# All high weights of a block ahead of its low weights in a three-layer float32 kernel

**Profile.** The page is one execution under the profiler, slowest core; times in us unless marked ns, Lnnn a source line. Parts: engine busy times, 40 slices in busy tenths (PEclk is TensorE's granted clock), DMA queues, the critical chain, the costliest instruction groups (busy, mean ns, idle before and its releaser), DMA issues.

```text
span 2345.3 us, 38634 instructions
## 1 busy us (share of the span) xinstructions
PE 2322.6 (99%) x14328; PEld 2043.4 (87%) x14328; DVE 1574.5 (67%) x1879; ACT 1177.4 (50%) x1563; POOL 133.5 (6%) x102
## 2 busy tenths in 40 slices
PE   9999999999999999999999999999999999999997
PEld 8888898888898888888888888888888888888886
DVE  7678768776768555788665666677655655655666
ACT  5445744466654444557555445544544544544542
POOL 0004012000012000000000000012000000000002
PEclk9999999999999999999999999999999999999999
DMA  7555555544446554455666555655665555655663
GB/s 249 172 171 171 168 168 183 174 162 162 153 158 200 196 188 158 160 186 178 195 188 188 188 188 179 197 188 175 193 197 187 189 190 182 192 191 181 189 194 119
DMA packets 117092, 424.88 MB, mean 181 GB/s; under 512 B 13343, under 2 KB 13623, under 8 KB 116968
## 3 DMA queue, kind: packets, MB, share of 16 engines
q1 hardware_dynamic: 114192, 415.29, 54.4%
q0 software_dynamic: 2112, 7.43, 1.0%
q10 hardware_dynamic: 664, 0.40, 0.1%
HBM read 420.88 MB, written 2.18 MB: 180 GB/s over the span
## 4 chain that ended last, share of the span: by engine, by line
PE 96%; DVE 2%; ACT 1%; issue 1%; DMA 0%; SPq 0%; DVEq 0%; ACTq 0%
PE GP L450 58%; PE GP L455 30%; PE GP L406 1%; PE PT L505 1%; PE GP L408 1%; PE GP L407 1%; PE OP L419 1%; PE LOG L526 1%; DVE WL L1107 1%; ACT WH L767 0%; DMA X<-x_dram 0%; PE LOG L580 0%; PE PT L419 0%; DVE S L1621 0%; DVE G L1173 0%
## 5 line engine op out<-in xcount | busy, mean ns | idle before, releaser
L1107 DVE TENSOR_TENSOR WL<-RAW,WH 128x1024 fp32r<-128x1024 f32 x784 | 976.0, 1255 | 645.8 <-ACT WH L767 642.4
L767 ACT ACTIVATE WH<-RAW 128x1024 fp32r<-128x1024 f32 x784 | 822.5, 1058 | 921.4 <-PE GP L455 864.6
L450 PE MATMUL GP<-H,WH 128*128 128x512 f32 x4064 | 1031.7, 396 | 0.2 <-DVE S L1137 0.2
L450 PEld LDWEIGHTS GP<-H,WH 128*128 128x128 f32 x4064 | 732.0, 189 | 141.8 <-issue 7.3
L455 PEld LDWEIGHTS GP<-H,WL 128*128 128x128 f32 x4064 | 554.6, 190 | 40.2
L455 PE MATMUL GP<-H,WL 128*128 128x256 f32 x4064 | 566.4, 282 | 0.0
L450 PE MATMUL GP<-G,WH 128*128 128x512 f32 x1792 | 448.8, 392 | 0.6 <-ACT WH L767 0.6
L450 PEld LDWEIGHTS GP<-G,WH 128*128 128x128 f32 x1792 | 322.3, 189 | 58.4 <-ACT WH L767 0.8
L455 PEld LDWEIGHTS GP<-G,WL 128*128 128x128 f32 x1792 | 244.5, 190 | 17.5
L455 PE MATMUL GP<-G,WL 128*128 128x256 f32 x1792 | 249.9, 282 | 0.0
L1129 DVE TENSOR_TENSOR S<-GP,LO 128x512 f32<-128x512 f32 (+1 forms) x145 | 99.3, 685 | 13.3 <-ACT LO L783 12.6
(11 more groups left out here) (231 smaller groups left out, 1221.4 us busy)
## 6 DMA issues: line engine op xcount, KB each, us to landing
RAW<-w_dram SPq DMA_DIRECT2D x784, 512.0 KB, 3.5
B<-bias_rows POOLq DMA_DIRECT2D x14, 512.0 KB, 4.7
X<-x_dram SPq DMA_DIRECT2D x4, 512.0 KB, 8.2
y_dram<-S SPq DMA_DIRECT2D x3, 512.0 KB, 2.8
y_dram<-S SPq DMA_DIRECT2D x2, 256.0 KB, 3.1
ONEHOT<-onehot_dram ACTq DMA_DIRECT2D x1, 148.5 KB
small<-small_dram ACTq DMA_DIRECT2D x1, 122.0 KB, 9.4
ident<-const_dram ACTq DMA_DIRECT2D x1, 64.0 KB
```

Source lines behind the costliest of these rows:

```text
L450: pe.matmul(ps[:, n], wh[:, k, n * P:(n + 1) * P], R2[:, k0 + 4 * j + k], start=(j == 0 and k == 0), stop=False, skip_group_check=True)
L767: act.activation(WH[:, slot], RAW[:, slot], ACT.Copy).then_inc(hi_ready, 1)
L1107: dve.tensor_tensor(WL[:, slot], RAW[:, slot], WH[:, slot].bitcast(F32), ALU.subtract)\
```

**Timings so far.**

| what | value |
|---|---|
| time, median of 3 runs (lowest to highest) | 2346.01 us (2344.64 to 2346.08) |
| time of the profiled execution / its span | 2347.12 us / 2345.3 us |
| TensorE busy with matmuls | 2322.6 us, 99% of the span |
| VectorE, ScalarE busy | 1574.5 us (67%), 1177.4 us (50%) |
| loads of weights, from issue to landing | 784 of 512 KB, median 3.5 us |
| granted TensorE clock, mean share of full speed | 0.997 |

**Reference program.**

```python
def even_layer(x, norm_g, w_in, ..., w_out, rel_bias):
    h = rms_norm(x, norm_g) @ w_in
    ...
    return x + jnp.concatenate([py, dy], axis=-1) @ w_out

def odd_layer(x, norm_g, w_in, ..., w_out, rel_bias):
    h = rms_norm(x, norm_g) @ w_in
    ...
    return x + (jax.nn.silu(gate) * o) @ w_out

def second_block(x, ...):
        h = rms_norm_2(x, norm_mix_g[l])
        proj = h @ w_in[l]
        ...
        x = x + (g_a * y_a + g_b * y_b + g_c * y_c) @ w_out[l]
        h = rms_norm_2(x, norm_mlp_g[l])
        x = x + jnp.square(jax.nn.relu(h @ w_mlp_up[l])) @ w_mlp_down[l]
    return rms_norm_2(x, final_g)
```

**Patch.** Where neither a tick nor a wait per slab stands between the slabs of a block, TensorE passes the high weights of all its slabs, then the low weights of all. A new semaphore, highs_used, tells that the high matmuls of a slab have ended; ScalarE waits for it before it writes a high slot, and VectorE now waits for subs_used (low matmuls ended) before it writes a low slot. Elsewhere the order of the matmuls stays, with the new semaphore raised after the last high matmul of a slab.

```diff
-                for j in range(nkt // 4):
-                    ...
-                    slot = take_high()
-                    wh = WH[:, slot].rearrange("p (k n) -> p k n", k=4)
-                    wl = WL[:, slot].rearrange("p (k n) -> p k n", k=4)
-                    for k in range(4):
-                        ...
-                            pe.matmul(ps[:, n], wh[:, k, n * P:(n + 1) * P], R2[:, k0 + 4 * j + k],
-                                      start=(j == 0 and k == 0), stop=False, skip_group_check=True)
-                    take_sub()
-                    for k in range(4):
-                        for n in range(2):
-                            mm = pe.matmul(ps[:, n, 1, :], wl[:, k, n * P:(n + 1) * P], R2[:, k0 + 4 * j + k, 0, :],
-                                           start=False, stop=(4 * j + k == nkt - 1), skip_group_check=True)
-                    mm.then_inc(subs_used, 1)
-                    sub.add()
-                    if tick:
-                        tick(j)
+                for group in [(j,) for j in range(nkt // 4)] if tick or ready or tiles is not None else [range(nkt // 4)]:
+                    for i, j in enumerate(group):
+                        ...
+                        pe.wait_ge(hi_ready, sub.value + i + 1)
+                        wh = WH[:, (sub.base + i) % AHEAD].rearrange("p (k n) -> p k n", k=4)
+                        for k in range(4):
+                            ...
+                                mm = pe.matmul(ps[:, n], wh[:, k, n * P:(n + 1) * P], R2[:, k0 + 4 * j + k],
+                                               start=(j == 0 and k == 0), stop=False, skip_group_check=True)
+                        mm.then_inc(highs_used, 1)
+                    for j in group:
+                        wl = WL[:, take_sub()].rearrange("p (k n) -> p k n", k=4)
+                        for k in range(4):
+                            for n in range(2):
+                                mm = pe.matmul(ps[:, n, 1, :], wl[:, k, n * P:(n + 1) * P],
+                                               R2[:, k0 + 4 * j + k, 0, :], start=False,
+                                               stop=(4 * j + k == nkt - 1), skip_group_check=True)
+                        mm.then_inc(subs_used, 1)
+                        sub.add()
+                        if tick:
+                            tick(j)
...
 # ScalarE, splits
-                        act.wait_ge(subs_used, sub.value - (AHEAD - 1))
+                        act.wait_ge(highs_used, sub.value - (AHEAD - 1))
                     act.activation(WH[:, slot], RAW[:, slot], ACT.Copy).then_inc(hi_ready, 1)
...
 # VectorE, splits
                     dve.wait_ge(hi_ready, sub.value + 1)
+                    if sub.i is not None or sub.base >= AHEAD:
+                        dve.wait_ge(subs_used, sub.value - (AHEAD - 1))
                     dve.tensor_tensor(WL[:, slot], RAW[:, slot], WH[:, slot].bitcast(F32), ALU.subtract)\
                        .then_inc(lo_ready, 1)
```

More of the change, by code:

```diff
@@ L345, in build @@
         hi_ready, lo_ready, subs_used = sem("hi_ready"), sem("lo_ready"), sem("subs_used")
+        highs_used = sem("highs_used")
         psum_free, lo_taken = sem("psum_free"), sem("lo_taken")
@@ L406, in three @@
                 pe.matmul(o, wh, r2[:, 0, :], start=start, stop=False, skip_group_check=True)
[L407 to L413, removed]
+                high = pe.matmul(o, wh, r2[:, 1, :], start=False, stop=False, skip_group_check=True)
+                return high, pe.matmul(o, wl, r2[:, 0, :], start=False, stop=stop, skip_group_check=True)
             def by_halves(o, w, r, start, stop):
@@ L436, in gemm @@
                 ps = halves_of(open_block())
-                for j in range(nkt // 4):
-                    if ready is not None:
-                        done, before, step = ready
-                        pe.wait_ge(done, before + step * (j + 1))
-                    slot = take_high()
-                    wh = WH[:, slot].rearrange("p (k n) -> p k n", k=4)
-                    wl = WL[:, slot].rearrange("p (k n) -> p k n", k=4)
-                    for k in range(4):
-                        if tiles is not None:
-                            pe.wait_ge(hl_ready, tiles + 4 * j + k + 1)
-                        for n in range(2):
-                            pe.matmul(ps[:, n], wh[:, k, n * P:(n + 1) * P], R2[:, k0 + 4 * j + k],
-                                      start=(j == 0 and k == 0), stop=False, skip_group_check=True)
-                    take_sub()
-                    for k in range(4):
-                        for n in range(2):
-                            mm = pe.matmul(ps[:, n, 1, :], wl[:, k, n * P:(n + 1) * P], R2[:, k0 + 4 * j + k, 0, :],
-                                           start=False, stop=(4 * j + k == nkt - 1), skip_group_check=True)
-                    mm.then_inc(subs_used, 1)
-                    sub.add()
-                    if tick:
-                        tick(j)
@@ new lines, in gemm @@
+                for group in [(j,) for j in range(nkt // 4)] if tick or ready or tiles is not None else [range(nkt // 4)]:
+                    for i, j in enumerate(group):
+                        if ready is not None:
+                            done, before, step = ready
+                            pe.wait_ge(done, before + step * (j + 1))
+                        pe.wait_ge(hi_ready, sub.value + i + 1)
+                        wh = WH[:, (sub.base + i) % AHEAD].rearrange("p (k n) -> p k n", k=4)
+                        for k in range(4):
+                            if tiles is not None:
+                                pe.wait_ge(hl_ready, tiles + 4 * j + k + 1)
+                            for n in range(2):
[5 more added lines that the diff above has]
+                        for k in range(4):
+                            for n in range(2):
+                                mm = pe.matmul(ps[:, n, 1, :], wl[:, k, n * P:(n + 1) * P],
[5 more added lines that the diff above has]
+                            tick(j)
@@ L478, in gemm_pair @@
                                 c = slice(m * P, (m + 1) * P)
-                                mm = three(halves[b][:, m], wh[:, k, c], wl[:, k, c], R2[:, kt],
-                                           start=(j == 0 and k == 0 and m % 2 == 0), stop=(j == 7 and k == 1))
+                                high, mm = three(halves[b][:, m], wh[:, k, c], wl[:, k, c], R2[:, kt],
+                                                 start=(j == 0 and k == 0 and m % 2 == 0), stop=(j == 7 and k == 1))
+                        high.then_inc(highs_used, 1)
                         mm.then_inc(subs_used, 1)
@@ L629, in _ @@
                             kt = 4 * half + 2 * g + k
-                            mm = three(ps[:, 2 * g + n], wh[:, g, k, c], wl[:, g, k, c], G2[:, kt],
+                            high, mm = three(ps[:, 2 * g + n], wh[:, g, k, c], wl[:, g, k, c], G2[:, kt],
                                        start=(k == 0 and n == 0), stop=(k == 1))
+                high.then_inc(highs_used, 1)
                 mm.then_inc(subs_used, 1)
@@ L707, in lru_gates @@
                         c = slice((4 * gate + n) * P, (4 * gate + n + 1) * P)
-                        mm = three(gate_sums(gate, n), WH[:, slot, c], WL[:, slot, c], XC2[:, 4 * half + n],
+                        high, mm = three(gate_sums(gate, n), WH[:, slot, c], WL[:, slot, c], XC2[:, 4 * half + n],
                                    start=(n % 2 == 0), stop=True)
+                high.then_inc(highs_used, 1)
                 mm.then_inc(subs_used, 1)
```

**Effect.** The kernel needs nearly the same time, 0.41% less.

The changed kernel takes 2336.19 us (median of 6 runs, 2334.61 to 2338.57), the kernel before 2346.05 us (6 runs). The ratio is 0.9959, with a 95% interval of 0.9949 to 0.9969: faster by about 10 us, 0.4%. The profiled execution took 2334.61 us, its span is 2332.8 us.

What follows compares the result with a forecast made beforehand. TensorE alone was taken to bound the stages changed; from 2346.05 us, about a third of at most 3.5 us (354 x 0.010) was expected to go, giving 2345.0 us, range 2339 to 2350.

Steps and rivals of the forecast that it cites:

- That TensorE alone sets the time in these stages: Where the change acts, a slab takes TensorE 2.79 us, the next follows at once; wide high matmuls waited only 0.2 us.
- That going from high to low and back costs nothing visible, 10 ns at most: Between high and low matmuls: 354 changes each way disappear, at most 10 ns a pair, 3.5 us, about a third expected.
- That the other engines have slack and their earlier slots bring nothing: Next block's low parts done near 13.4 us, needed from 18.5; high slots free earlier; weights needed a block later.
- The way to be slower: VectorE's low parts and loads bunch, TensorE waits 0.5 us in each of 134 groups: 67 us, 2413 us; chance slower 0.08.

**Why the prediction was wrong.**

The prediction was 2345.0 us, no change, in a range from 2339 to 2350; 2336.19 us was measured, against 2346.05 us before.

**The main cause of the outcome**: high matmuls (512 columns) that follow low ones (256 columns) start slowly, and the change takes 354 such starts away. The first five take 233, 236, 228, 233 and 231 ns, the later ones 227; with the 8 ns that the first low ones are early, a change to the low ones and back costs about 20 ns. A block of four slabs fell from 11.18 to 11.11 us; over all blocks that comes to 7.46 us. With the new order alone the kernel took 2340.43 us against 2346.9 us before, 6.5 us less; with the new order in runs of two slabs in place of four, and the slots freed apart, 2338.21 us. The smaller part comes from the slots: with only the slots freed apart, in the old order, it took 2343.67 us, 3.2 us less.

**That TensorE alone sets the time in these stages** held: before and after, one matmul starts behind the other, and the idle time that the page shows there is below 1 us.

**That going from high to low and back costs nothing visible, 10 ns at most** is the step that failed. It compared the mean of six high matmuls, 232 ns, with the gap from the last high to the first low one, 220 ns, and found no break. But four of these six belong to the slow start (in that slab 236, 228, 233 and 230 ns), so that mean was itself slow; the pace to compare with is that of the last ones, 227 ns. The cost isn't a gap at the change but is spread over the matmuls behind it. With 10 ns as the most, the term was 3.5 us, a third of it expected; by the starts of the matmuls it is 7.46 us.

**That the other engines have slack and their earlier slots bring nothing** failed too. There was slack where the order changed: the loads came bunched, and ScalarE waited for them 195.1 us in all where it had waited 10.2 us, but TensorE did not wait for it. The earlier high slots, however, act also where the order stays. There ScalarE's and VectorE's work for the attention stands in line behind the splits of the weights, and TensorE waited for it in three places of the kernel before: 1.8 us for squares (SQ), 0.9 us for a copy of a transposed tile (TF), 0.6 us for a high part (WH). With the slots freed apart alone, the first wait fell to 0.9 us, the other two went, and the kernel was 3.2 us faster; in its trace 2.5 us of the lead arise at these three places. With the order alone all three stayed. This was to be seen beforehand in the list of what TensorE waits for; the prediction looked only at waits of the products with the weights.

**The way to be slower**, bunched low parts and loads that make TensorE wait 0.5 us in every group, didn't come about: runs of 32 matmuls follow each other without a gap.

The 99% of the page told nothing of this gain. The Trainium skill says so ("Perfetto Trace Analysis", Identifying the Most-Contended Engine): the busy share of matmuls is no good measure of the distance to the limit, because they overlap. This case agrees: 99% before and 99% after, with 0.4% of the time between them.

What makes the slow start inside TensorE isn't shown. It doesn't come with a new slab, its wait or its slot (no change at places 9, 17 and 25 of long runs), nor with the other set of weights: in a kernel that made the low matmuls 512 columns wide too, they all take 227 ns where high and low alternate. Nor does it need low matmuls ahead: in that kernel it is still there behind transposes of 128 columns (235, 233, 236, 224, 231, 236, 228, 233 and 231 ns from the second on, then 227). Width, moving operand and the half of the sum that is written were changed together there; they weren't taken apart.

**What to carry to other kernels.**

Where TensorE is full and matmuls of two widths alternate, putting those of one width together can pay. To see whether it will, read the time from start to start by place in a run, and compare the first with the last, not with the mean. What a change frees earlier can pay off in a stage that it isn't about, so list every wait of the busiest engine, also outside the stage, before calling the rest slack. A saving of tens of nanoseconds counts when it comes hundreds of times: 63 ns in each of 110 blocks made 6.9 us of this one.

**What the hardware showed that was not expected.**

- Wide matmuls (512 columns) behind narrow ones (256) reach their pace of 227 ns only at the sixth: 233, 236, 228, 233, 231. Behind transposes of 128 columns they start slowly as well (235, 233, 236 ns and so on, in the kernel with all matmuls of the products wide). Narrow ones behind wide ones begin fast, at 113 and 119 ns, then keep 120 ns, for however long the run is (up to 32 here).
- For these fp32r matmuls the settled time from start to start is 227 ns at 512 columns and 120 ns at 256, with 1.00 granted (2.4 GHz) in the stretch from 2250 to 2275 us. So 256 columns more take 107 ns, and some 13 ns come with each matmul whatever its width, an estimate from these two times. The Trainium skill ("TensorE: Matmul & The Clock Gate", Part 1, on the gap between matmuls) gives columns ÷ 2.4 GHz and about 2.5 ns for bf16, 215.7 ns at 512; the measurement here is higher and decides for this type.
- The granted clock fell in the middle of work. In the kernel before it was 0.66 on the mean of the 5 us shown above, part of them at 1.2 GHz and the rest at 2.4, after 5 us at 1.00 in which TensorE was busy for 3.18 us. By the mean, 5 x 0.34 = 1.7 us of work at full clock are missing, an estimate. A second such stretch lay at 135 to 140 us, also 0.66; TensorE had been busy for all of the 5 us before it, 2.03 us of that with 64 matmuls of two columns. In the profiled execution of the changed kernel both windows show 1.00.
